# State-space heads: off-diagonal exponentials on ScalarE from PSUM, part of the weighing on GpSimd, one fp32r broadcast

### Which function is being tuned?

```python
def _ssd_chunked(xh, dt, a_head, b_in, c_in):
    xdt = (xh.astype(f32) * dt[..., None]).reshape(bsz, nc, q, ng, nr, hp)
    a = jnp.moveaxis((dt * a_head).reshape(bsz, nc, q, ng, nr), 2, -1)
    a_cs = jnp.cumsum(a, axis=-1)
    ...
    seg = jnp.exp(jnp.where(causal, a_cs[..., :, None] - a_cs[..., None, :], -jnp.inf))
    cb = jnp.einsum("bclgn,bcsgn->bcgls", cc, bc)
    att = cb[:, :, :, None] * seg
    y_diag = jnp.einsum("bcgrls,bcsgrp->bclgrp", att, xdt)
    ...
```

### What was edited?

ScalarE takes the off-diagonal blocks of segments 0 to 2 straight from PSUM, with the negated column as its bias; VectorE makes differences for the four diagonal blocks alone, and ScalarE takes their exponentials in two further activations. VectorE weighs segment 0, GpSimd segments 1 to 3. The row `acs` is split into a rounded high part and a low remainder, stacked on 48 partitions (rows 16 to 31 are zero), and one fp32r product with a chooser adds them. A bank of sums is now free after the exponentials. GpSimd's weighings stand in its program between its weight tiles.

```diff
+    def part_rows(self, dve, step):
+        s, (high, low) = self.s, (self.acs_parts[k:k + SSD_HEADS, :] for k in (0, 2 * SSD_HEADS))
+        n = 3 * SSD_HEADS
+        dve.tensor_tensor(self.choose, s.eye[0:n, 0:SSD_HEADS], s.eye[0:n, 2 * SSD_HEADS:n], ALU.add)
+        dve.wait_ge(s.rows_done.sem, s.rows_done.at(1))
+        step(dve.tensor_copy(high, self.acs))
+        dve.tensor_tensor(low, self.acs, high.bitcast(F32), ALU.subtract).then_inc(self.cols_ready.sem, 1)
...
         if h >= 4:
-            pe.wait_ge(self.diff_ready.sem, self.diff_ready.at(h - 3))
-        pe.matmul(self.sum_bank(h), s.eye[0:SSD_HEADS, h:h + 1].broadcast_to([SSD_HEADS, P]), self.acs, start=True, stop=True).then_inc(self.bc_ready.sem, 1)
+            pe.wait_ge(self.exp_ready.sem, self.exp_ready.at(h - 3))
+        pe.matmul(self.sum_bank(h), self.choose[:, h:h + 1].broadcast_to([3 * SSD_HEADS, P]), self.acs_parts, start=True, stop=True).then_inc(self.bc_ready.sem, 1)
...
         for a in range(TT):
-            ins = dve.tensor_scalar(self.att[h % 4][:, SEG[a]:SEG[a] + seg_width(a)], self.sum_bank(h)[:, a * P:T],
-                                    self.acs_col[:, a, h:h + 1], 0.0, ALU.subtract, ALU.min)
+            ins = dve.tensor_scalar(self.att[h % 4][:, SEG[a]:SEG[a] + P], self.sum_bank(h)[:, a * P:(a + 1) * P],
+                                    self.minus_acs[:, a, h:h + 1], 0.0, ALU.add, ALU.min)
         ins.then_inc(self.diff_ready.sem, 1)
 
     def exp(self, act, h):
+
+        att = self.att[h % 4]
         act.wait_ge(self.diff_ready.sem, self.diff_ready.at(h + 1))
-        act.activation(self.att[h % 4], self.att[h % 4], ACT.Exp).then_inc(self.exp_ready.sem, 1)
-
-    def weigh(self, dve, h):
-        dve.wait_ge(self.exp_ready.sem, self.exp_ready.at(h + 1))
-        dve.tensor_tensor(self.att[h % 4], self.att[h % 4], self.cb[:, h // 8, :], ALU.mult).then_inc(self.att_ready.sem, 1)
+        for a in range(TT - 1):
+            act.activation(att[:, SEG[a] + P:SEG[a] + seg_width(a)], self.sum_bank(h)[:, (a + 1) * P:T], ACT.Exp, bias=self.minus_acs[:, a, h:h + 1])
+        first = att[:, 0:2 * T].rearrange("p (b t) -> p b t", b=2)[:, :, 0:P]
+        second = att[:, SEG_LEN - 4 * P:SEG_LEN].rearrange("p (b t) -> p b t", b=2)[:, :, P:2 * P]
+        act.activation(first, first, ACT.Exp)
+        act.activation(second, second, ACT.Exp).then_inc(self.exp_ready.sem, 1)
+
+    def weigh(self, eng, h, segments, done):
+
+        own = slice(SEG[segments[0]], SEG[segments[-1]] + seg_width(segments[-1]))
+        eng.wait_ge(self.exp_ready.sem, self.exp_ready.at(h + 1))
+        eng.tensor_tensor(self.att[h % 4][:, own], self.att[h % 4][:, own], self.cb[:, h // 8, own], ALU.mult).then_inc(done.sem, 1)
+
+    def weigh_first(self, dve, h):
+        self.weigh(dve, h, (0,), self.att_ready)
+
+    def weigh_others(self, pool, h):
+        if h == 0:
+            pool.wait_ge(self.cb_done.sem, self.cb_done.at(8))
+        self.weigh(pool, h, (1, 2, 3), self.others_ready)
...
         pe.wait_ge(self.att_ready.sem, self.att_ready.at(2 * j + 2))
+        pe.wait_ge(self.others_ready.sem, self.others_ready.at(2 * j + 2))
...
+    def on_pool(pool):
+        for _ in range(5):
+            yield
+        for h in range(SSD_HEADS):
+            if h in (2, 12):
+                yield
+            x.weigh_others(pool, h)
```

In `linears_beside`, GpSimd's program calls this generator once after each weight tile that it makes:

```diff
+            other = beside.pool(pool) if beside.pool else iter(())
             for n in range(ahead, count):
                 hi, lo = halves(n)
                 pool.wait_ge(s.hi_made.sem, split0 + n + 1)
                 pool.tensor_tensor(lo, raw(n), hi.bitcast(F32), ALU.subtract).then_inc(s.lo_made.sem, 1)
+                next(other, None)
             next_low(pool)
+            for _ in other:
+                pass
```

More of the change, by code:

```diff
@@ L676, with __init__ @@
 class Beside:
-    def __init__(self, quanta, share, pe, act, dve, sync=None, act_end=None, lead=0):
+    def __init__(self, quanta, share, pe, act, dve, sync=None, act_end=None, lead=0, pool=None):
         self.quanta, self.share, self.pe, self.act, self.dve, self.sync, self.act_end = quanta, share, pe, act, dve, sync, act_end
+        self.pool = pool
         self.lead = lead
@@ L1758, in __init__ @@
         self.s = s
-        self.dt, self.e, self.w, self.d, self.acs = row(34), row(35), row(36), row(29), row(45)
-        self.dt_col, self.acs_col = (s.small[:, 64 + 64 * k:128 + 64 * k].rearrange("p (a h) -> p a h", a=TT) for k in range(2))
+        self.dt, self.e, self.w, self.d, self.acs = row(34), row(35), row(36), row(29), row(35)
+        self.acs_parts, self.choose = s.rounded(45)(0)[0:3 * SSD_HEADS, :], s.chooser[0:3 * SSD_HEADS, :]
+        self.dt_col, self.minus_acs = (s.small[:, 64 + 64 * k:128 + 64 * k].rearrange("p (a h) -> p a h", a=TT) for k in range(2))
         self.xdt = v(8, 8).rearrange("p a t -> p (a t)").rearrange("p (t c) -> p t c", t=TT)
@@ L1765, in __init__ @@
         (self.rows_ready, self.cols_ready, self.x_ready, self.x_done, self.cb_ready, self.cb_done, self.bc_ready,
-         self.diff_ready, self.exp_ready, self.att_ready, self.y_ready, self.y_done, _) = s.beside_sems
+         self.diff_ready, self.exp_ready, self.att_ready, self.y_ready, self.y_done, self.others_ready) = s.beside_sems
     def steps_on_act(self, act):
@@ L1787, in steps_on_dve @@
         step(dve.tensor_scalar(e, s.dt_raw, 0.0, None, ALU.max))
+        dve.memset(self.acs_parts.bitcast(F32), 0.0)
         step(dve.tensor_tensor(dt, e, d, ALU.add))
@@ L1804, in take_rows @@
         dve.wait_ge(self.rows_ready.sem, self.rows_ready.at(1))
-        dve.tensor_copy(self.acs_col.rearrange("p a h -> p (a h)"), s.ps[3][:, 0:64])
+        dve.tensor_scalar(self.minus_acs.rearrange("p a h -> p (a h)"), s.ps[3][:, 0:64], -1.0, None, ALU.mult)
         dve.tensor_copy(self.dt_col.rearrange("p a h -> p (a h)"), s.ps[2][:, 0:64]).then_inc(self.cols_ready.sem, 1)
-        dve.wait_ge(self.cols_ready.sem, self.cols_ready.at(1))
+        dve.wait_ge(self.cols_ready.sem, self.cols_ready.at(2))
     def turn_values(self, pe, n):
@@ L1844, in sums @@
         if h == 0:
-            pe.wait_ge(self.cols_ready.sem, self.cols_ready.at(1))
+            pe.wait_ge(self.cols_ready.sem, self.cols_ready.at(2))
         if h == 2:
@@ L1889, in passed @@
         s = self.s
-        for c, n in ((self.rows_ready, 1), (self.cols_ready, 1), (self.x_ready, 8), (self.x_done, 8), (self.cb_ready, 8), (self.cb_done, 8),
-                     (self.bc_ready, 16), (self.diff_ready, 16), (self.exp_ready, 16), (self.att_ready, 16), (self.y_ready, 8), (self.y_done, 8),
+        for c, n in ((self.rows_ready, 1), (self.cols_ready, 2), (self.x_ready, 8), (self.x_done, 8), (self.cb_ready, 8), (self.cb_done, 8),
+                     (self.bc_ready, 16), (self.diff_ready, 16), (self.exp_ready, 16), (self.att_ready, 16), (self.others_ready, 16), (self.y_ready, 8), (self.y_done, 8),
                      (s.rows_exp, 2), (s.rows_sum, 1), (s.rows_log, 1), (s.rows_done, 1)):
@@ L1938, in on_dve @@
         x.steps_on_dve(dve, step)
+        x.part_rows(dve, step)
         x.take_rows(dve)
@@ L1947, in on_dve @@
             for h in (2 * j, 2 * j + 1):
-                x.weigh(dve, h)
+                x.weigh_first(dve, h)
                 if h + 2 < SSD_HEADS:
@@ L1953, in on_dve @@
         x.take_heads(dve, x.PAIRS - 1)
-    linears_beside(s, [part("w_z", s.x_split, store(lambda t: s.sz[:, t, :]))], Beside(20, 1.0, on_pe, on_act, on_dve, lead=21))
+    def on_pool(pool):
[5 more added lines that the diff above has]
+            x.weigh_others(pool, h)
+    linears_beside(s, [part("w_z", s.x_split, store(lambda t: s.sz[:, t, :]))], Beside(20, 1.0, on_pe, on_act, on_dve, lead=21, pool=on_pool))
     x.passed()
@@ L2604, in build @@
     s.par = nc.alloc_sbuf_tensor("params_sb", [P, I["params"].shape[1]], F32)
+    small_at = nc.sbuf_base
     s.small = nc.alloc_sbuf_tensor("small", [P, 256], F32)
+    s.chooser = nc.alloc_sbuf_tensor_at("chooser", [P, SSD_HEADS], F32R, offset=-(-small_at // 32) * 32 + 64)[:]
     arena_at = nc.sbuf_base
```

### Where does the old version spend its time?

The page is one execution under the profiler, slowest core; times in us unless marked ns, Lnnn a source line. Parts: engine busy times, 40 slices in busy tenths (PEclk is TensorE's granted clock), DMA queues, the critical chain, the costliest instruction groups (busy, mean ns, idle before and its releaser), DMA issues. The chain is left out here.

```text
span 3943.6 us, 39308 instructions
## 1 busy us (share of the span) xinstructions
PE 3594.8 (91%) x14310; PEld 2392.8 (61%) x14310; DVE 2283.3 (58%) x4202; ACT 1487.4 (38%) x3070; POOL 1248.7 (32%) x842
## 2 busy tenths in 40 slices
PE   9989998999999999998687777778779999999999
PEld 7856686788788778643232232233238666678887
DVE  4773533766746373576777777677751863253161
ACT  1233243543232552244444444445443553433231
POOL 0012352454410014233333333333322222244443
PEclk9999999999999999999999999999999999999999
DMA  3211231225622222699999999999972111122222
GB/s 125 91 60 58 75 129 43 86 96 207 236 75 96 99 89 94 269 421 421 418 412 422 421 405 421 421 399 421 421 297 106 50 63 54 64 87 96 89 98 81
DMA packets 113677, 790.36 MB, mean 200 GB/s; under 512 B 13072, under 2 KB 13264, under 8 KB 21840
## 3 DMA queue, kind: packets, MB, share of 16 engines
q0 software_dynamic: 73728, 536.90, 32.9%
q1 hardware_dynamic: 39760, 250.97, 17.8%
HBM read 785.73 MB, written 2.10 MB: 200 GB/s over the span
## 5 line engine op out<-in xcount | busy, mean ns | idle before, releaser
L3113 PE MATMUL bank<-arena 128*128 128x512 f32 x1984 | 963.7, 613 | 245.4 <-ACT arena L3168 224.9
L3113 PEld LDWEIGHTS bank<-arena 128*128 128x128 f32 x1984 | 349.2, 191 | 825.0 <-issue 804.0
L3216 DVE SCALAR_TENSOR_TENSOR arena<-arena,bank 128x1024 f32<-128x1024 f32 x512 | 624.7, 1220 | 343.8 <-DMA arena<-in_experts,arena 341.4
L999 PE MATMUL bank<-rounded,weights_hi 128*128 128x512 f32 (+1 forms) x2056 | 798.0, 388 | 24.3 <-DVE rounded L1099 7.3
L938 POOL TENSOR_TENSOR weights_lo<-weight_ring,weights_hi 128x1024 fp32r<-128x1024 f32 (+3 forms) x219 | 512.0, 2339 | 949.5 <-ACT weights_hi L1027 949.3
L1001 PE MATMUL bank<-rounded,weights_lo 128*128 128x512 f32 (+1 forms) x2056 | 792.6, 385 | 0.0
L1000 PE MATMUL bank<-rounded,weights_hi 128*128 128x512 f32 (+1 forms) x2056 | 792.3, 385 | 0.0
L3203 POOL DMA_INDIRECT arena<-in_experts,arena x512 | 481.7, 941 | 853.6 <-PE bank L3113 709.0
L1027 ACT ACTIVATE weights_hi<-weight_ring 128x1024 fp32r<-128x1024 f32 (+3 forms) x271 | 270.0, 996 | 723.0 <-PE bank L1001 721.1
L999 PEld LDWEIGHTS bank<-rounded,weights_hi 128*128 128x128 f32 x2056 | 387.7, 189 | 109.7 <-issue 22.9
L1001 PEld LDWEIGHTS bank<-rounded,weights_lo 128*128 128x128 f32 x2056 | 387.5, 188 | 77.8
(11 more groups left out here) (466 smaller groups left out, 4555.1 us busy)
## 6 DMA issues: line engine op xcount, KB each, us to landing
arena<-in_w_ada SPq DMA_DIRECT2D x48, 512.0 KB, 8.2
weight_ring<-in_w_up SPq DMA_DIRECT2D x22, 1024.0 KB
weight_ring<-in_w_down SPq DMA_DIRECT2D x8, 1408.0 KB
weight_ring<-in_w_ga SPq DMA_DIRECT2D x8, 1024.0 KB
weight_ring<-in_w_gb SPq DMA_DIRECT2D x8, 1024.0 KB
weight_ring<-in_w_q SPq DMA_DIRECT2D x8, 1024.0 KB
arena<-in_experts,arena POOLq DMA_INDIRECT x512
weight_ring<-in_w_mlp1a SPq DMA_DIRECT2D x8, 1024.0 KB
```

What stands on the lines that cost most here:

```text
L999: pe.matmul(out, hi[:, k - k0, :], x.hi(k), start=first, stop=False)
L3113: mm = pe.matmul(total[:, half * T:(half + 1) * T], diag[:, j, :], rows[:, j, D + half * T:D + (half + 1) * T], start=i % SLOTS == 0, stop ...
L3216: dve.scalar_tensor_tensor(row, row, 1.0, tokens(i // SLOTS), ALU.mult, ALU.mult, accum_out=dots[:, i:i + 1]).then_inc(s.dotted.sem, 1)
```

### How fast was the old version?

| quantity | value |
|---|---|
| median of three runs | 3946.71 us (3945.88 to 3951.5) |
| the profiled execution, its span | 3943.6 us |
| TensorE busy over the span | 3594.8 us (91%) |
| VectorE busy over the span | 2283.3 us (58%) |
| ScalarE busy over the span | 1487.4 us (38%) |
| GpSimd busy over the span | 1248.7 us (32%) |
| granted TensorE clock, 220 to 290 us | 1.00 |
| exponential of one head, mean of 16 | 1270 ns |

### What was predicted before the run?

VectorE was taken to bound the head pairs; relieved, they come about 5.5 us apart, not 6.8, eight in about 41 us instead of 50, so about 9 us off 3946.7: 3937.5 us, range 3931 to 3944.

### Faster or slower?

Change in run time: -0.20%.

| | before | after |
|---|---|---|
| median of 21 runs each | 3947.81 us | 3940.49 us |
| ratio after to before, 95% interval | | 0.9980 (0.9974 to 0.9985) |
| the profiled execution, its span | 3943.6 us | 3932.2 us |
| from the first to the last matmul of the heads' products | 50.0 us (236.0 to 286.0) | 42.9 us (233.7 to 276.6) |
| length of the state-space stage, by the marks below | 101.71 us | 93.16 us |

What follows compares the result with a forecast made beforehand.

Steps and rivals of the forecast that it cites:

- VectorE bounds the stretch and gives the time back: From about 226 to 286 us, VectorE works without pause on weighings and differences; relieving it gains about 9 us.
- from 3.3 to 1.7 us a head: VectorE per head: four 128-column differences, about 1.1 us, plus a 512-column weighing, 0.6 us, in place of 3.3 us.
- a chain (difference, two exponentials, GpSimd, product) with two pairs in flight: Heads' pairs: chain of some 8 us, two pairs in flight, so about 5.5 us pair to pair, not 6.8.
- The term for GpSimd, 1.9 us a head: GpSimd's weighing of 768 columns a head, at 2520 ns per 1024 columns, takes about 1.9 us.
- that for VectorE's weighing, 0.6 us: VectorE's 512-column weighing per head, by columns 0.4 of 1.48 us, takes 0.6 us.
- its rival: GpSimd, slowed by VectorE on the same memory to 4 us a head: pair 8 us, near 3956 us; slower 0.07.
- The first pair was to start 1 us earlier: Start of the heads' products: perhaps 1 us earlier, given back by two extra row operations on VectorE.
- the row operations: Two extra operations on VectorE, expected to give back the first pair's perhaps 1 us earlier start.
- a shorter stage passes on to the end: Next stage's loads are issued after this one ends, so the gain of about 9 us should stay.

### Why was the prediction right in direction and size, and where steps of it were not?

**The main cause.** The kernel is faster because VectorE no longer makes the differences of the off-diagonal blocks; ScalarE takes their exponentials straight from PSUM ("ScalarE's part" below). Before the change, VectorE set the pairs, the products of two heads at a time on TensorE. The timeline of TensorE in the kernel before shows it, by two pairs from the middle:

```profile
242.92 2.37 PE L1879 MATMUL bank<-arena 128*64 128x512 f32 x16 [1.06 <-DVE arena L1867]
...
250.04 2.37 PE L1879 MATMUL bank<-arena 128*64 128x512 f32 x16 [1.25 <-DVE arena L1867]
```

They are 7.12 us apart, and VectorE's instructions of a pair, by their starts, are two times 1.84 us of differences and 1.40 us of weighing and one result of 0.66 us, 7.14 us. The stage is measured here from ScalarE's last evictions of the stage in front to the issue of the first load of the next stage. With ScalarE's part alone put into the kernel before, it took 94.22 us instead of 101.71, 7.49 us less, of the 8.55 us that the whole change takes off it. In both traces the granted clock was 1.00 over the stage. With ScalarE's part alone taken out of the changed kernel, the time could not be told from that of the kernel before (ratio 0.9997, 0.9987 to 1.0007). The stage of that one trace was 0.92 us shorter than before; for some 13 us of it the granted clock was 0.50 (1.2 GHz in place of 2.4), at which two products of a pair took 4.17 and 4.54 us in place of 2.37. By an estimate from the distances of the pairs, 4 us of the stage went with that, so at full clock the other parts without ScalarE's may be worth up to about 5 us.

**That VectorE bounds the stretch and gives the time back** was right. The prediction had VectorE go from 3.3 to 1.7 us a head; the four differences came out as forecast, 1.12 us for 1.92. The 1.7 us were too few all the same: in the middle of the changed stretch VectorE, without a gap, needed 5.3 us a pair (243.38 to 248.72 us). The result of a pair, 0.66 us, was left out, and the weighings were drawn out, as said below.

**That the pairs would then be set by a chain (difference, two exponentials, GpSimd, product) with two pairs in flight, at 5.5 us,** was so at two places only. By its own numbers, 8 us for two pairs, the chain would give 4 us a pair, so the 5.5 us did not follow from it. ScalarE waited 15.0 us for VectorE in this stretch, so the exponentials were not what was short. In the changed kernel five of the eight pairs start 0.14 to 0.16 us after GpSimd has weighed their second head; ahead of the second and the seventh pair's weighings GpSimd's program has a weight tile of 2.36 and 2.88 us, which the prediction left out of the pair. The other three start 0.10 to 0.11 us after VectorE's weighing. The limit of two pairs in flight was felt behind those two tiles: the products of the second and the sixth pair waited for GpSimd, and VectorE stood idle 2.36 and 2.37 us for the broadcasts behind them. The pairs came 5.8 us apart on the mean ((274.52 - 233.74) / 7). That the forecast of 5.5 lay near was luck.

**The term for GpSimd, 1.9 us a head, was too small, and that for VectorE's weighing, 0.6 us, too.** Alone they take 1.82 and 0.68 us, as forecast; over all sixteen heads of the changed kernel, most of them beside each other, the means are 2.15 and 1.18 us. A weighing of VectorE begun at 233.84 us lasted 2.63 us, until 236.47, because a weight tile on GpSimd ran until 235.92. VectorE's differences, which read PSUM, took 1.11 to 1.13 us for four whether GpSimd was busy or not. The Trainium skill states this in SBUF — State Buffer, "Who interferes with whom": a VectorE instruction with two inputs in SBUF contends with a GpSimd instruction that reads SBUF, the shared port pair is an exclusive lock, the order of issue decides which of the two is blocked, and outside VectorE's two-port modes an instruction with at most one SBUF input stays clear. This trace agrees, with the 2.63 us against 0.68 and the unmoved 1.11 us. The prediction had this only in its rival, at a price (4 us a head on GpSimd) that was far from the 2.15 us measured.

**The part on GpSimd was taken as a share of the gain; it costs a little.** With VectorE weighing everything again and the rest of the change kept, the stage took 91.58 us, 1.58 us less than with the whole change, and the ratio to the kernel before was 0.9961 (0.9948 to 0.9973) against 0.9980 (0.9974 to 0.9985). VectorE then needs 5.53 us a pair, less than the 5.8 us that the pairs take with GpSimd in them. In the traces as they are, ScalarE's part takes 7.49 us off the stage, the short broadcast (one fp32r product in place of two fp32 passes) behind it 2.64 us more, and the weighing on GpSimd gives 1.58 us back: 8.55. But in the trace with all weighing on VectorE the granted clock was 0.50 from 234.0 to 237.2 us: the first pair's product took 4.07 us in place of 2.37, and VectorE stood idle 1.12 us behind it. So at full clock, by estimate, that stage would take about 90.5 us, the short broadcast would be worth about 3.8 us and the weighing on GpSimd would cost about 2.7. (With the two fp32 passes put back alone into the changed kernel, the stage grew by 3.72 us.) The changed kernel and the one with all weighing on VectorE are 7.9 us apart in their medians, more than the stage explains, and where the rest lies is open. With GpSimd at two segments instead of three the stage took 89.82 us in one trace, at full clock; the timed runs, at a ratio of 0.9975 (0.9963 to 0.9986), don't tell it from the changed kernel, and of the 1.76 us to the stage with no weighing on GpSimd about 1.1 us are the clock. The split of the cost between GpSimd's own slowness and its hold on VectorE was not measured apart.

**The sum.** The stretch from the first to the last matmul of the heads' products went from 50.0 to 42.9 us, where the prediction had 41. The first pair was to start 1 us earlier with nothing left of it; it starts 1.45 us earlier, counted from those evictions in front of the stage (48.95 against 50.40 us), and the row operations cost nothing, since the first broadcast comes 40.7 us behind them in both kernels. So the missing 1.9 us in the pairs were nearly balanced, by luck, by 1.45 us ahead of them, and 9 us forecast stand against 8.55 us in the stage. That a shorter stage passes on to the end was right: the next stage's first load is issued when this one ends, and the runs gained 7.3 us (5.9 to 10.3).

### What carries over to other kernels?

When work is taken off the bounding engine, price each receiver with its whole queue: what else stands in its program ahead of the new work, and whether it holds up the very engine that was to be relieved. A change of several parts should be tried part by part: here one part made seven eighths of the gain, and another took some of it back. How much of a load a slower engine should take has to be measured: of four segments, three on GpSimd made the stage 1.58 us longer than none, and whether two are better than none is not shown: the 1.76 us between their traces is mostly a lower clock in one of them. So look at the granted clock of a stage before two traces of it are compared.

### What did the runs show of the hardware that was not expected?

- VectorE and GpSimd instructions of two SBUF operands took turns here, one waiting for the other: a 512-column weighing took 0.68 us alone and 2.63 us when it began 2.08 us ahead of the end of a GpSimd tile.
- The order of starting decides who waits: with all weighing on VectorE, GpSimd's own tile of 1024 columns took 3.45 us instead of 2.38 us, having begun at 232.24 us, under a weighing that ran from 231.99 to 233.47.
- Two broadcasts of 512 columns took 1.98 us as fp32 over 16 partitions and 0.72 us as one fp32r product over 48 each.
- In this stage TensorE's granted clock fell from 1.00 to 0.50 (2.4 to 1.2 GHz) in two of the seven traces, twice while TensorE stood idle (5.68 and 3.53 us in all) and once just behind 2.38 us of idle time; the products that followed took 4.07 to 4.54 us in place of 2.37. In the changed kernel the clock stayed at 1.00 with 3.04 us of idle time ahead of the first pair.
